# Interleaving the first two experts of a streamed mixture of 32 experts, and moving the second bias and the embedding from the last experts to the first ones

**Profile.** How to read it: one execution, slowest core, us unless ns; L and a number is a source line. 1 busy time by engine, 2 the same in 40 slices (tenths; PEclk the granted TensorE clock), 3 DMA queues, 4 the chain that set the end, 5 groups by cost and what they waited for, 6 DMA issues and landing times.

```text
span 1229.0 us, 14152 instructions
## 1 busy us (share of the span) xinstructions
PE 1174.8 (96%) x5765; PEld 589.6 (48%) x5765; DVE 394.4 (32%) x717; ACT 220.9 (18%) x335; POOL 45.1 (4%) x32
## 2 busy tenths in 40 slices
PE   9999999999999999999998989899999989999997
PEld 8988888874343443434342433333333334343436
DVE  2679954643122222122121222221212121212127
ACT  4766554340000000000000000000000000000027
POOL 6600000010000000000000000000000000000000
PEclk9999999999999999999999999999999989999998
DMA  8545498797999999999999999999999999999980
GB/s 279 196 169 206 137 333 322 275 383 294 430 427 428 430 426 428 429 428 430 427 428 428 429 429 428 428 428 430 428 428 428 430 426 428 429 427 428 427 338 35
DMA packets 62664, 459.50 MB, mean 374 GB/s; under 512 B 7417, under 2 KB 17025, under 8 KB 37538
## 3 DMA queue, kind: packets, MB, share of 16 engines
q1 hardware_dynamic: 62626, 458.95, 90.6%
HBM read 457.87 MB, written 1.06 MB: 373 GB/s over the span
## 4 chain that ended last, share of the span: by engine, by line
PE 72%; DMA 21%; DVE 4%; ACT 1%; issue 1%; ACTq 0%; SPq 0%; DVEq 0%
PE bank L1055 25%; PE bank L1093 15%; DMA vz<-in_w_dram 9%; DMA wring<-in_w_dram 6%; DMA pairs<-in_w_dram 6%; PE bank L731 5%; PE bank L733 5%; PE bank L732 5%; PE bank L1012 5%; PE bank L1021 3%; PE bank L1061 2%; PE bank L1086 1%; PE bank L796 1%; PE bank L806 1%; PE bank L801 1%; DVE pg_lo L2082 1%
## 5 line engine op out<-in xcount | busy, mean ns | idle before, releaser
L1055 PE MATMUL bank<-pairs,hT 128*64 128x512 f32 x864 | 196.5, 603 | 11.0 <-DMA pairs<-in_w_dram 7.9
L1055 PE MATMUL bank<-wring,hT 128*64 128x512 f32 x840 | 188.6, 595 | 9.8 <-DMA wring<-in_w_dram 9.7
L2048 DVE TENSOR_SCALAR xbcT<-bank 128x512 f32<-128x512 f32 x32 | 22.1, 692 | 529.2 <-PE bank L1061 529.2
L1055 PEld LDWEIGHTS bank<-pairs,hT 128*64 128x64 f32 x864 | 60.5, 138 | 133.6 <-issue 116.4
L1093 PE MATMUL bank<-wring,xbcT 128*64 128x512 f32 x512 | 116.0, 602 | 3.1 <-DVE xbcT L2067 3.1
L1055 PEld LDWEIGHTS bank<-wring,hT 128*64 128x64 f32 x840 | 58.0, 137 | 127.2 <-issue 106.6
L1093 PE MATMUL bank<-pairs,xbcT 128*64 128x512 f32 x480 | 107.4, 596 | 7.3 <-DVE xbcT L2067 6.3
L1551 ACT ACTIVATE xbcT<-xbcT 128x512 f32<-128x512 f32 x32 | 20.2, 631 | 486.0 <-DVE xbcT L2048 486.0
L1055 PE MATMUL bank<-vz,hT 128*64 128x512 f32 x336 | 78.6, 599 | 5.2 <-DMA vz<-in_w_dram 5.2
L1556 ACT ACTIVATE xbcT<-bank 128x512 f32<-128x512 f32 x30 | 17.9, 597 | 348.6 <-PE bank L1093 348.6
L733 PE MATMUL bank<-blk_split,a_hi 128*128 128x512 f32 x192 | 74.8, 389 | 0.0
(11 more groups left out here) (317 smaller groups left out, 1293.3 us busy)
## 6 DMA issues: line engine op xcount, KB each, us to landing
wring<-in_w_dram SPq DMA_DIRECT2D x85, 2048.0 KB, 34.4
pairs<-in_w_dram SPq DMA_DIRECT2D x84, 2048.0 KB, 33.3
vz<-in_w_dram SPq DMA_DIRECT2D x21, 2048.0 KB, 33.3
pairs<-in_w_in_dram SPq DMA_DIRECT2D x28, 1024.0 KB, 5.2
pairs<-in_w_branch_a_dram SPq DMA_DIRECT2D x4, 1024.0 KB, 6.6
pairs<-in_w_branch_b_dram SPq DMA_DIRECT2D x4, 1024.0 KB, 6.5
pairs<-in_w_out_dram SPq DMA_DIRECT2D x4, 1024.0 KB, 4.9
wring<-in_w_dram SPq DMA_DIRECT2D x3, 1024.0 KB, 9.1
```

The costliest lines, as they stand in the source:

```text
L1055: last = mm(bank[dh * SLOTS:(dh + 1) * SLOTS, :], xgT[:, k, :], row[:, off + dh * W:off + (dh + 1) * W], start=(k == 0), stop=False, skip_ ...
L2048: ts(g_sb, GLU[:, :], LIMIT, None, ALU.min).then_inc(g_done, 1)
```

**Timings so far.**

| what | value |
|---|---|
| time, median of 3 (range) | 1225.96 us (1225.86 to 1228.15) |
| profiled execution: its time, its span | 1230.73 us, 1229.0 us |
| PE busy | 1174.8 us (96%) |
| DMA rate in nearly every slice from 307 us to 1168 us | 426 to 430 GB/s |
| chain that ended last | PE 72%, DMA 21%, DVE 4% |
| four embeddings, L1251, 16 matmuls | 8.4 us busy |
| TensorE starts expert 0 | 277.5 us |
| TensorE ends w2 of expert 31 | 1193.8 us |

**Reference program.**

```python
def moe_ffn(h, w_router, b_router, w1, b1, w2, b2):
    logits = (t @ w_router + b_router)            # 256 tokens, 32 experts
    top_val, top_idx = lax.top_k(logits, TOP_K)
    gate = jax.nn.softmax(top_val, axis=-1)
    ...
        hid = xb @ w1[e] + b1[e]                  # w1: 1024 x 2048 float32
        glu, lin = jnp.split(hid, 2, axis=-1)
        act = glu * jax.nn.sigmoid(SWIGLU_ALPHA * glu) * (lin + 1)   # both clamped at 7
        return act @ w2[e] + b2[e]                # w2: 1024 x 1024 float32
    ...
x = x + jax.nn.sigmoid(rms_norm(x, ple_norm) @ w_ple_gate) * (p @ w_ple_proj)
```

**Patch.** The first two experts are interleaved as the last two were: w1 of both, then w2 of both, with one gather for both ahead of them. Chunk 0 has a place outside the nine (in `ga` and in the first half of `xbcT`), so that chunk 9 is wholly loaded ahead too; chunks 10 and 11 are loaded in halves, each half when the half that it replaces has been used. The second bias goes into the first two experts, the embedding into experts 2 to 5, which are written out, and the loop goes over experts 6 to 29. The branch then holds the last two experts alone. ScalarE's and VectorE's loops follow. Some semaphores of small loads are merged.

```diff
-EMBED_AT = {26: (0, 0), 27: (0, 1), 28: (1, 0), 29: (1, 1)}
-BIAS_AT = {25: range(2)}
+EMBED_AT = {2: (0, 0), 3: (0, 1), 4: (1, 0), 5: (1, 1)}
+PEELED = 2 + len(EMBED_AT)
+FIRST_TWO = [(0, c) for c in range(4)] + [(1, c) for c in range(4)] + [(0, 4), (0, 5), (1, 4), (1, 5)]
 LAST_TWO = ([(E_LAST - 1, c) for c in range(4)] + [(E_LAST, c) for c in range(4)]
             + [(E_LAST - 1, 4), (E_LAST - 1, 5), (E_LAST, 4), (E_LAST, 5)])
+HALVED = (10, 11)
...
+def piece(g):
+
+    if g < len(FIRST_TWO):
+        return FIRST_TWO[g]
+    if g >= NCH * (E - 2):
+        return LAST_TWO[g - NCH * (E - 2)]
+    return divmod(g, NCH)
+
+
+def arrivals(g):
+
+    return g // NSLOT + (g % NSLOT != 0)
...
-        first_row = flat(ga)
 
         xc = flat(xbcT)
+        first_row = [flat(ga), xc[:, 0:2 * F]]
...
-                    load_row(0, 1, slots[0][:, 2 * F:], loaded[0])
-                    load_row(NSLOT, 0, slots[0][:, 0:2 * F], p_row_loaded)
+                    load_chunk(NSLOT)
...
-            load_row(0, 0, first_row, row_loaded)
+            load_row(0, 0, first_row[0], row_loaded)
             for b, part in [(b, part) for b in range(HALVES) for part in range(2)]:
                 weights_used(sp, HALF_OF["wo", b, part])
                 load_chunk(4 + 2 * b + part)
                 if (b, part) == (1, 0):
                     sp.wait_ge(b1_low, 2)
                     load(b2_all, b2[0], b2_loaded)
+            load_row(0, 1, first_row[1], row_loaded)
             load(wpp, w_ple_proj[0].rearrange("(k p) n -> p k n", p=P), wpp_loaded)
 
-            sp.wait_ge(chunk_used, 1)
-            load_row(NSLOT, 1, slots[0][:, 2 * F:], loaded[0])
-            for g in range(NSLOT + 1, 2 * NCH):
+            for n, g in enumerate(HALVED):
+                sp.wait_ge(row_half_used, 2 * NATURAL.index("pg") + n + 1)
+                load_row(g, 0, slots[g % NSLOT][:, 0:2 * F], halved[n])
                 sp.wait_ge(chunk_used, g - NSLOT + 1)
-                load_chunk(g)
+                load_row(g, 1, slots[g % NSLOT][:, 2 * F:], loaded[g % NSLOT])
...
-            def units_of(j, at, arrived, side, alone=False, first=False, between=None):
-
-
-                if side == 0 and not alone:
+            def units_of(j, at, arrived, side, alone=False, first=False, second=False, between=None):
+
+
+                if side == 0 and not alone and not second:
                     pe.wait_ge(selT_done, j)
                 xgT = xgT_of[0 if alone else 1 - side]
                 if first:
-                    pe.wait_ge(first_rows, 2)
+                    pe.wait_ge(first_rows, 1)
                 else:
                     pe.wait_ge(xg_done, j + 1 + (not alone and side == 1))
                 def inner(c, kk, bank, off):
 
                     k = RW1 * c + kk
-                    row = first_row if first and k == 0 else at(c)[:, kk * 2 * F:(kk + 1) * 2 * F]
...
+                    row = first_row[k] if first and c == 0 else at(c)[:, kk * 2 * F:(kk + 1) * 2 * F]
...
+                        if second and c == 0 and kk == 0:
+                            pe.wait_ge(loop_step, 1)
                         last = inner(c, kk, LIN, F)
+                        if first and kk == 0 and c in (1, 2):
+                            last.then_inc(row_half_used, 1)
...
+            def first_two():
+
+                def stream(e):
+                    def spot(c):
+                        return FIRST_TWO.index((e, c))
+
+                    def at(c):
+                        return slots[spot(c) % NSLOT]
+
+                    def arrived(c):
+                        g = spot(c)
+                        if g == 0:
+                            pe.wait_ge(row_loaded, 32)
+                            return
+                        if g in HALVED:
+                            pe.wait_ge(halved[HALVED.index(g)], 16)
+                        pe.wait_ge(loaded[g % NSLOT], 16 * arrivals(g))
+
+                    return at, arrived
+
+                def first_turned(c):
+
+                    if c == 1:
+                        pe.wait_ge(gateT_done, 1)
+                        turned_units(0)
+                    if c == 2:
+                        pe.wait_ge(actT_done, 1)
+                        selected(TB)
+
+                def third_chosen():
+
+                    pe.wait_ge(g_done, 2)
+                    pe.wait_ge(sel_done, 3)
+
+                def third_rows(c):
+
+                    gather(third_chosen, bank=GLU)
+
+                def second_chosen(c):
+
+                    selected(TB)
+
+                units_of(0, *stream(0), 0, alone=True, first=True)
+                pe.wait_ge(g_done, 1)
+                units_of(1, *stream(1), 0, second=True, between=first_turned)
+                rows_out(actT, *stream(0), between=third_rows)
+                pe.wait_ge(selT_done, 1)
+                turned_units(1)
+                pe.wait_ge(acc_zeroed, 1)
+                second_bias(0)
+                pe.wait_ge(y_copied, 1)
+                scatter(lambda: None)
+                pe.wait_ge(actT_done, 2)
+                rows_out(actT, *stream(1), between=second_chosen)
+                second_bias(1)
...
-                pe.wait_ge(sel_done, 1)
+                pe.wait_ge(sel_done, 2)
...
-                        last = mm(bank[:, k * SLOTS:(k + 1) * SLOTS], rows_of(t, 4 * h + k),
-                                  sel[t][:, 0:SLOTS], start=(t == 0), stop=(t == TT - 1))
-                last.then_inc(first_rows if h == 0 else gathered, 1)
+                        last = mm(bank[:, k * P:(k + 1) * P], rows_of(t, 4 * h + k), sel[t],
+                                  start=(t == 0), stop=(t == TT - 1))
+                last.then_inc(gathered, 1)
...
-            pe.wait_ge(row_loaded, 16)
-            streamed(0, 0, first=True)
-            pe.wait_ge(acc_zeroed, 1)
+            first_two()
+            for n, (j, half) in enumerate(EMBED_AT.items()):
+                if n:
+                    pe.wait_ge(embed_done, n)
+                streamed(j, j, side=j % 2, extra=lambda: embed(*half))
+            pe.wait_ge(embed_done, len(EMBED_AT))
             with pe.Fori(0, LOOPED // PE_GROUP) as i:
-                for r in range(1, PE_GROUP + 1):
+                for r in range(PEELED, PEELED + PE_GROUP):
                     streamed(PE_GROUP * i + r, r, i, side=r % 2)
-            def unrolled():
-
-                for j in range(LOOPED + 1, E - 2):
-                    def extra():
-                        if j in EMBED_AT:
-                            embed(*EMBED_AT[j])
-                        if j in BIAS_AT:
-                            for dh in BIAS_AT[j]:
-                                second_bias(dh)
-
-                    if j - 1 in EMBED_AT:
-                        pe.wait_ge(embed_done, list(EMBED_AT).index(j - 1) + 1)
-                    streamed(j, j, side=j % 2, extra=extra)
-                last_two()
-
             pe.wait_ge(extra_done, 1)
             n = pe.value_load(n_extra[0:1, 0:1], min_val=0, max_val=OVF - 1)
             with pe.If(n > 0):
 
-                unrolled()
+                last_two()
...
-            with act.Fori(0, LOOPED + 1) as j:
+            gated(0)
+            gated(1)
+            for n in (NCH + W1C, 2 * NCH):
+                act.wait_ge(chunk_used, n)
+                fn(y_sb, YB[:, :], ACT.Copy).then_inc(y_copied, 1)
+            for n, (j, (b, t)) in enumerate(EMBED_AT.items()):
                 gated(j)
+                act.wait_ge(embed_filled, n + 1)
+                fn(yproj(t, b), LIN[:, :], ACT.Copy).then_inc(embed_done, 1)
                 take_y(j)
-            for j in range(LOOPED + 1, E - 2):
-                gated(j)
-                if j in EMBED_AT:
-                    b, t = EMBED_AT[j]
-                    act.wait_ge(embed_filled, list(EMBED_AT).index(j) + 1)
-                    fn(yproj(t, b), LIN[:, :], ACT.Copy).then_inc(embed_done, 1)
-                take_y(j)
+            with act.Fori(0, LOOPED) as i:
+                gated(i + PEELED)
+                take_y(i + PEELED)
...
-            select(0)
+            select(0, 2)
...
+            def first_gathered(e, h, bank):
+                rows = bank[:, :].rearrange("p (k e s) -> p k e s", k=4, e=2)
+                return tt(xgT_of[e][:, 4 * h:4 * h + 4, :], rows[:, :, e, :],
+                          fgain[:, 4 * h:4 * h + 4].unsqueeze(2).to_broadcast([P, 4, SLOTS]), ALU.mult)
+
+            dve.wait_ge(gathered, 1)
+            first_gathered(0, 0, YB).then_inc(first_rows, 1)
+            dve.wait_ge(gathered, 2)
+            first_gathered(0, 1, TB).then_inc(xg_done, 1)
+            first_gathered(1, 0, YB)
+            first_gathered(1, 1, TB).then_inc(xg_done, 1)
...
-            with dve.Fori(0, E // 2 - 1) as i:
-                expert(2 * i, ahead=2)
-                expert(2 * i + 1, odd=True)
+            expert(0)
+            expert(1, ahead=1, side=0, bank=GLU)
```

(69 more changed lines are left out.)

**Predicted.** Loads and TensorE share the bound: loads pace the steady experts, TensorE's own work sets the end after the loop. Terms -3 + 1.6 gave about -1.4 us, so 1224.6 us; range 1220 to 1229.

**Outcome.** Run time stayed within half a per cent, up by 0.24%.

The changed kernel takes 1229.66 us (median of 15, 1226.78 to 1234.52); the kernel before, timed beside it 15 times, takes 1225.96 us (1224.95 to 1229.18). The ratio is 1.0024 with an interval of 1.0015 to 1.0032: slower by about 3 us (2.9 by the ratio, 3.7 between the medians). The forecast was 1224.6 us. The profiled execution took 1231.05 us with a span of 1229.3 us.

The account below looks back on a forecast made before the run.

Parts of the forecast that it names:

- 3 us gained at the last experts: Behind the loop: with bias and embeddings gone, expert 30 starts effectively at about 1134 us instead of 1137.17, 3 us earlier.
- 1.6 us lost at the first ones: First experts: later use of chunk 16 delays releases by 6.5 us, eats 5 us of slack, pushes loads 1 to 2 us back.
- The stall's price: TensorE's 3.09 us standstill at the branch plus slow clock, about 6.1 us together, now expected right before expert 30.
- The forecast's own way to slower: Half-clock bias in front blocks loads 4 us more; second slow stretch after the stall before expert 30: 1229.5 us; slower 0.22.
- The front: First experts: half a chunk more fits (2.4 us), start 0.5 us later, chunk 16 used at about 362 us instead of 355.6.

**Why the prediction was wrong.**

The forecast was 1.4 us faster: 3 us gained at the last experts, 1.6 us lost at the first ones. Measured is about 3 us slower (1229.66 us against 1225.96, ratio 1.0024). In the profiles, counted from the router's logits to the start of expert 30's second w2 product, the changed kernel needs 909.90 us, and the kernel before 906.30 us in a second profile, which is a usual one: 3.6 us more. Behind that product all the kernels need the same 50.6 to 50.7 us, so the time is decided by then.

**Main cause of the outcome: the branch's stall now lies where too little hides it.** TensorE's branch asks whether any expert has more than 64 tokens; it stood ahead of expert 25 and now stands ahead of the last two experts, and TensorE stands still at it for 2.6 to 3.1 us. With the branch taken out the changed kernel falls from 1229.66 to 1226.89 us, and from a ratio of 1.0024 to one of 1.0008 (0.9999 to 1.0016) that can't be told from the kernel before; its profile gives 2.8 of the 3.6 us. The same edit in the kernel before moves nothing (1226.6 us beside 1226.45, ratio 1.0001). There the stall came after expert 24, and five more experts gave TensorE, which is 2.2 us an expert faster than the loads (54.25 us for two against 58.73), the time to catch up. In the changed kernel it comes right ahead of the last two: a stall of 3.12 us, then 8.78 us for 32 matmuls that take 7.09 at full clock. Expert 30's second w2 product then starts at 1178.66 us although its weights landed at 1175.96: TensorE is 2.7 us late. In the usual profile of the kernel before the weights landed at 1175.48 and the product started at 1175.53.

The Trainium skill (Runtime: NRT & Kernel Launch, Instruction fetch mechanics) says that a taken branch to code that isn't at hand must fetch it before execution goes on. The trace agrees: in each of the five profiles with the branch one 16 KiB packet of the kind "instruction" starts within 0.3 us of the start of the stall (at 1132.7 us in the changed kernel, where the stall starts at 1132.46), and in the two kernels with the branch taken out there is neither packet nor stall at this place. The load of the branch's value goes with the same edit, so its share of the stall is not told apart here.

**The step that failed: 3 us to be gained late.** The prediction took bias, embedding, stall and slow clock behind the loop for time on the path, as TensorE started expert 30 nine microseconds after its first load could be there. Two things were wrong with that.
- The execution that it was read from was unusual (1230.73 us; of 79 timed executions of this kernel four took more than 1230 us). Run once more, the unchanged kernel had the bias in 3.62 us and not 5.17, the product behind it in 7.02 and not 8.82, and reached expert 30's second w2 product 4.9 us earlier. The change of -1.4 us was then laid on the median of 1225.96 us, while it had been worked out against an execution of 1230.73. Laid on that one it gives 1229.3, and the changed kernel's median is 1229.66; but that sets one slow execution beside a median (the changed kernel's own profiled execution took 1231.05 us), and the closeness is luck.
- Expert 30's first load was the wrong place to look. In the interleaved end the loads set the pace again at its second w2 chunk, which lands 38 to 39 us after expert 30's first place comes free. With bias and embedding left out altogether the kernel before gains nothing (1226.04 us, ratio 0.9996, 0.9985 to 1.0007), since TensorE then waits for exactly that load until 1175.73 us; with them it gets there at 1175.53 us, as the load lands. So the late work that the change removes was free in a usual execution.

**The stall's price** was entered as about 6.1 us in both places, and so fell out of the sum. It was worth 0 in the old place and 2.8 us in the new one. This is the second half of the same error: a stall costs what is left of it after the waits for loads that follow, and five experts have more of them than two.

**The forecast's own way to slower,** 1229.5 us, is near the measured time in number, but only half of it happened: the stall was followed by a slow stretch, while the bias in front ran at full clock (two halves of 1.91 us).

**The front** behaved as forecast in kind. The half chunk more is loaded (379 GB/s from 270 to 280 us, where there were 221), expert 0 starts 0.7 us later (forecast 0.5), and the stream of loads is blocked right behind the use of chunk 16 (229 GB/s from 360 to 365 us). The sizes were less good. That the use came at about 362 us as forecast is luck: the bias, put at 5.2 us, took 3.8, and the logits happened to come 1.6 us later in this profile. Counted from the logits the use of chunk 16 moved by 5.1 us, not 6.5. Of the 1.6 us that the front was to cost, 0.4 us are found in the landing of chunk 177 and 0.7 us in the account below.

The two parts of the change work against each other. The interleaving alone (without the branch) brings chunk 147 3.4 us earlier after expert 0's start, as forecast, and lets chunk 177 land 834.1 us after it; with bias and embedding in front as well chunk 177 comes 1116.68 - 279.86 = 836.8 us after expert 0's start. Counted from the logits chunk 177 lands at 847.5 us in the kernel before (second profile), at 845.0 with the interleaving alone, at 850.9 with bias, embedding and branch moved but no interleaving, and at 847.9 with both: one part gives the stream 2.5 us, the other takes 3.4. The move alone takes 1231.99 us (ratio 1.0039, 1.0025 to 1.0054), the interleaving alone, without the branch, 1226.15 us (0.9994, 0.9982 to 1.0007).

**The account,** in profiles from the logits to expert 30's second w2 product: 906.3 us before, +0.7 us for what the front leaves (the changed kernel against the unchanged one, both without branch: 907.08 and 906.40), +2.8 us for the branch, 909.9 us with rounding. The 0.7 us rests on one execution of each; the medians without branch, 1226.89 and 1226.6, do not contradict it but can't show it.

**Left open.** In the profiles of the kernel before in which the loads set the pace behind the loop, the waits for loads behind chunk 153 end some 1.5 us later than the steady 58.7 us for twelve chunks would have it. The traces show that this is one late load: loads land 4.9 us apart, but chunk 155 (second profile), chunk 166 (without branch) and chunk 157 (without bias and embedding) come 6.2 to 6.5 us after the one ahead, and all later ones are shifted. The changed kernel has such a gap too, near 593 us at chunk 70 (5.86 us, and 6.43 without the branch), so it is no advantage of either kernel. A 16 KiB instruction packet starts 2 to 6 us before each of these landings, but others of its kind come without a late load, so the cause is not shown. Of the five profiles with the stall four have the slow stretch behind it; what decides is open as well.

**What to carry to other kernels.**

Where loads and TensorE run almost level, ask of every piece of work that is moved what waits behind it: work that is followed by the slack of many experts was free here, while the same stall next to the last two experts cost 2.8 us, and the same bias and embedding put ahead of the use of chunk 16, on which the refilling of the nine places waits, held the stream of loads back by about 3 us. Follow the loads to the last place at which TensorE can still wait for them, not only to the next one. And compare the profiled execution's time with the median first: if it is 5 us over, as here, a difference worked out inside it must not be laid on the median, and a second profile of the same kernel is worth more than any finer sum.

**What the runs showed of the hardware.**

- A stall of TensorE of about 3 us is followed by half clock in some executions only: 8.78 us for 32 matmuls in the changed kernel behind a stall of 3.12 us, 7.09 us for the same 32 behind one of 3.08 us in the kernel with bias, embedding and branch moved but no interleaving (granted clock 0.79 and 1.00 over the 8 us from the start of the stall). Stalls of 2.62 and 2.64 us in two profiles of the kernel before (one of them without bias and embedding) were followed by half clock too (14.79 us for 60 matmuls that take 13.03). The Trainium skill (TensorE: Matmul & The Clock Gate, Part 1) has the clock at 1.2 GHz when idle and at 2.4 GHz when busy. The trace agrees in these two levels: behind the stall of 3.09 us the granted clock is 0.50 from 988 to 992 us and 1.00 from 996 us on. A value between them, such as the 0.57 from 330 to 335 us behind the bias in the kernel with the move alone, is a mean: it is 0.50 up to 334 us there and 1.00 from 335 us on.
- The second bias, eight matmuls with 32 rows of weights, was likewise at full clock in the second profile of the kernel before (3.62 us) and in the changed kernel (two halves of 1.91 us), and slower in four profiles (5.17, 4.43, 4.39 and 3.95 us). In the first three of these the product right behind it took 8.82, 9.56 and 9.60 us instead of 7.02 to 7.09; in the fourth the embedding behind it took 3.24 us instead of 1.91. In the kernel before without its branch there was no stall ahead of it, so the stall isn't what it needs.
- One queue of 2 MiB loads holds 426 to 430 GB/s in nearly every slice of 860 us. The Trainium skill (DMA: Bandwidth & Descriptors, Where 436 GB/s comes from) puts the ceiling at 435 GB/s; the trace agrees, at 98% of it. The same section of the Trainium skill says that for transfers between HBM and SBUF a limit of about 358 GB/s on the HBM side binds; the measured 428 GB/s is above that, and the measurement decides.
